# Two rows of the first modulation product move from VectorE to TensorE, and one quarter of its columns is finished alone

## The chip, the cores and the metric

The kernel runs on one core of one Trainium2 chip. The metric is device time in microseconds for one execution; a time quoted for a kernel is the median of its runs. TensorE multiplies, VectorE (DVE) and ScalarE (ACT) do elementwise work, GpSimd (POOL) helps, and SyncE (SP) only issues the transfers (DMAs) from HBM into on-chip memory. Every engine works through its own list in order and waits on semaphores for the others.

## What is computed

Two transformer blocks on 256 tokens of width 2048, all in 32-bit floats. The part that matters here is the very start of the first block: a vector `c` of length 2048 goes through silu and is multiplied by a 2048 x 12288 matrix; the first two pieces of 2048 columns of the product are the shift `sh1` and the scale `sc1`, which modulate the normalised input before the first large projection.

```python
c_act = jax.nn.silu(c)
mod = c_act @ w_ada[l] + b_ada[l]
sh1, sc1, gt1, sh2, sc2, gt2 = jnp.split(mod, 6, axis=-1)
h = modulate(rms_norm(x, g_mix[l]), sh1, sc1)      # h * (1 + sc1) + sh1
z = h @ w_in[l]
...
```

## The kernel before

Everything from `z = h @ w_in` on needs `sh1` and `sc1`, so the kernel begins with their product. It needs 2 x 2048 columns of `w_ada`, 2048 rows deep. The rows are cut into 16 tiles of 128 (`KT` = 16; a tile of 128 rows is called row kt here), one per transfer.

**Early part, columns 0 to 1535 of both halves (three quarters: EARLY = 3, NB = 512).** SyncE issues `early_piece(kt)` for kt = 0 to 15, each 128 x 3072 floats (1536 KB), into a ring of four slots (`SLOTS`), `ada0[:, kt % 4]`. The semaphore `ada0_in{slot}` tells of its landing. VectorE's `early_add(kt)` multiplies a piece by the 128 values of `c_act` of that row (one for each partition, `cact[:, kt]`) and adds it to the accumulator `acc0`; `ada0_sum` counts the adds, and SyncE waits for add kt - 4 before it refills a slot. After the 16th add TensorE sums over the partitions in `first_columns(kc)`, for each of the quarters kc = 0, 1, 2: eight products of a 128 x 128 block of `acc0` as the stationary operand with one moving column of ones. This leaves the eight columns of `sh1` and `sc1` of the quarter in a PSUM bank `aux`. VectorE's `first_modulation(kc)` adds the biases and makes `sh_mix`, `gs_mix` (`gs_made`).

**Late part, the last quarter.** `late_piece(kt)` brings 128 x 1024 floats a row, `late_add(kt)` adds them to `acc1`, and `first_columns(3)` sums them, just before the last third of quarter 2 of the projection.

**The projection (phase A).** The weights `w_in` come in slabs of 1024 KB (`raw`, ring of four). Each is split twice, in halves numbered idx = 0, 1, ...: ScalarE writes the high part `whi` (L903), VectorE the low part `wlo` (L1367, `lo_made`). TensorE's `half()` then does 12 matmuls of 128x512 from them (L431 to L433), with `act_hi` and `act_lo`, the high and low parts of the modulated input. ScalarE makes `act_hi` and VectorE `act_lo` (`tt_lo`) for two tiles at a time: `first_high` and `first_affine`/`first_low` for quarter 0, and `first_pair`/`first_low` for quarters 1 and 2. The order in phase A is, for each quarter kc = 0 to 3, three column groups g of two halves each. So halves 0 and 1 are (kc 0, g 0), halves 2 and 3 (kc 0, g 1), halves 4 and 5 (kc 0, g 2), and half 16 is the first of (kc 2, g 2).

Each engine's order is written out by hand. ScalarE: split 0, `first_high` 0 and 1, splits 1 to 3, the four `first_pair` of quarters 1 and 2 (they wait for `gs_made` 2 and 3), splits 4 to 18. A split from number 4 on also waits for the half four before it. VectorE, after the adds: `first_modulation(0)`, affine, low and split for halves 0 and 1, `first_modulation(1)`, `first_modulation(2)`, splits 2 and 3, `late_add` 0 and 1, and then split idx and `late_add(idx - 2)` in turn for idx = 4 to 17, with `first_low` between them after idx 5, 6, 11 and 12. SyncE: the 16 early pieces (the input `x` between the fourth and the fifth), four slabs, eight late pieces, then slabs and late pieces in turn.

Of the kernel before, what the change touches and what calls it, by code (L numbers as in the profile page):

```python
# [5 lines left out]
P = 128  # L6
# [4 lines left out]
NB = 512  # L11
# [55 lines left out]
def build_program(nc, A, out):  # L67
# [182 lines left out]
    def _(sp):  # L250
# [32 lines left out]
        def early_piece(kt):  # L283

            if kt >= SLOTS:
                sp.wait_ge(sem("ada0_sum"), kt - SLOTS + 1)
            sp.dma_start(ada0[:, kt % SLOTS, :].rearrange("p (b n) -> p b n", b=2), w_first[kt * P:(kt + 1) * P, :, 0:EARLY * NB]
                         ).then_inc(sem(f"ada0_in{kt % SLOTS}"), 16)

        def late_piece(kt):  # L290

            slot, place = kt // 2 % SLOTS, kt % 2 * 2 * NB
            sp.wait_ge(sem("ada0_sum"), KT - SLOTS + slot + 1 if kt < 2 * SLOTS else KT + kt // 2 * 2 - 2 * SLOTS + 2)
            sp.dma_start(ada0[:, slot, place:place + 2 * NB].rearrange("p (b n) -> p b n", b=2), w_first[kt * P:(kt + 1) * P, :, EARLY * NB:D]
                         ).then_inc(sem(f"ada0_in{slot}"), 16)

# [124 lines left out]
    def _(pe):  # L421
# [78 lines left out]
            turn(X, g)  # L500
        pe.wait_ge(sem("tt_free"), KT // 2)

        def first_columns(kc):

            acc, c0 = (acc0, kc * NB) if kc < EARLY else (acc1, 0)
            if kc >= 2:
                pe.wait_ge(sem("gs_made"), kc - 1)
            for j in range(8):
                c = c0 + j % 4 * P
                m = pe.matmul(aux[kc % 2][:, j:j + 1], acc[:, j // 4, c:c + P], ones[:, 0:1], start=True, stop=True)  # L510
            m.then_inc(sem("ada0_T"), 1)

        pe.wait_ge(sem("ada0_sum"), KT)
        for kc in range(EARLY):
            first_columns(kc)
        for kc in range(4):
            for g in range(3):
                if (kc, g) == (EARLY - 1, 2):
                    pe.wait_ge(sem("ada0_sum"), 2 * KT)
                    first_columns(EARLY)  # L520
                for i in range(2):
                    if g == 0:
                        pe.wait_ge(sem("tt_lo"), 2 * kc + i + 1)
                    half(0, "A", 48, 6 * kc + 2 * g + i, g, 4 * kc + 2 * i, kc == 0 and i == 0, kc == 3 and i == 1,
                         banks=aux[2:4] if g == 2 else None)

        def project_ix():

# [825 lines left out]
    def _(dve):  # L1354
        pairs, affine, links = [0], [0], [0]

        def link(op):

            links[0] += 1
            op.then_inc(sem("dve_link"), 1)  # L1360
            dve.wait_ge(sem("dve_link"), links[0])
# [98 lines left out]
        link(dve.tensor_tensor(g_n0, g_n0, g_fin, ALU.mult))  # L1460
        dve.tensor_tensor(cact, c_col, csg, ALU.mult).then_inc(sem("cact_made"), 1)
        dve.wait_ge(sem("cact_made"), 1)
        dve.nop().then_inc(free1, 1)
        dve.wait_ge(free1, 1)
        dve.nop().then_inc(free1, 1)

        def early_add(kt):

            dve.wait_ge(sem(f"ada0_in{kt % SLOTS}"), 16 * (kt // SLOTS) + 16)
            acc, new = acc0[:].rearrange("p b n -> p (b n)"), ada0[:, kt % SLOTS, :]  # L1470
            if kt == 0:
                m = dve.tensor_scalar(acc, new, cact[:, kt:kt + 1], None, ALU.mult)
            else:
                dve.wait_ge(sem("ada0_sum"), kt)
                m = dve.scalar_tensor_tensor(acc, new, cact[:, kt:kt + 1], acc, ALU.mult, ALU.add)  # L1475
            m.then_inc(sem("ada0_sum"), 1)

        def late_add(kt):
# [4 lines left out]
            if kt == 0:  # L1483
                m = dve.tensor_scalar(acc, new, cact[:, kt:kt + 1], None, ALU.mult)
            else:
                dve.wait_ge(sem("ada0_sum"), KT + kt)
                m = dve.scalar_tensor_tensor(acc, new, cact[:, kt:kt + 1], acc, ALU.mult, ALU.add)
            m.then_inc(sem("ada0_sum"), 1)

        def first_modulation(kc):  # L1490

            c = slice(4 * kc, 4 * kc + 4)
            dve.wait_ge(sem("ada0_T"), kc + 1)
            dve.tensor_tensor(sh_mix[:, c], aux[kc % 2][:, 0:4], b_sh1[:, c], ALU.add)
            link(dve.tensor_tensor(gs_mix[:, c], aux[kc % 2][:, 4:8], b_sc1[:, c], ALU.add))
            dve.scalar_tensor_tensor(gs_mix[:, c], gs_mix[:, c], 1.0, g_mix[:, c], ALU.add, ALU.mult).then_inc(sem("gs_made"), 1)

        def first_affine(g):
# [8 lines left out]
            s = slice(2 * g, 2 * g + 2)  # L1507
            dve.tensor_tensor(lo[:, s, :], src, hi[:, s, :].bitcast(fp32), ALU.subtract).then_inc(sem("tt_lo"), 1)

        for kt in range(KT):  # L1510
            early_add(kt)
            if kt == 5:
                dve.wait_ge(sem("par_T"), 2)
# [755 lines left out]
```

## Time and profile before

| what | value |
|---|---|
| median of 3 runs | 2845.11 us (2838.48 to 2845.51) |
| the profiled execution | 2843.72 us |
| its span, first to last instruction | 2841.9 us |
| TensorE busy | 2707.1 us, 95% of the span |
| VectorE busy | 1809.9 us, 64% |
| ScalarE busy | 1293.5 us, 46% |
| HBM | 206 GB/s over the span |
| mean granted TensorE clock | 0.982 |

### The profile page before, as it was taken

Reading aid. Unit: us, or ns where it says so; the run is one execution under the profiler, and the core shown is the slowest. Engines: PE = TensorE matmul, PEld = TensorE weight load, DVE = VectorE, ACT = ScalarE, POOL = GpSimd, SP = SyncE. Lnnn points to the kernel's source line nnn. Section 1 sums busy time; section 2 is a strip of 40 time slices with the busy share of each in tenths; the row PEclk is TensorE's granted clock in tenths of the full one; section 3 lists DMA queues with packets and bytes.
Section 4 is the critical chain, followed back from the end, with each engine's and each line's share of the span. In section 5 each row is a group of like instructions: output and inputs, shape, how many; then the busy total and the mean of one; then the engine's idle time right before and its main releaser. Section 6 shows DMA issues by size and latency. Waiting matters only on the chain.

```text
span 2841.9 us, 33681 instructions
## 1 busy us (share of the span) xinstructions
PE 2707.1 (95%) x12235; PEld 2217.3 (78%) x12235; DVE 1809.9 (64%) x1981; ACT 1293.5 (46%) x1532; POOL 249.2 (9%) x202
## 2 busy tenths in 40 slices
PE   1899999999998999999999999989989999999999
PEld 0787887887786888888888887875778888888887
DVE  6867776877677666666667845666455555555554
ACT  1434554445435444444444644443444444444443
POOL 0000001000010000000112200023001111111110
PEclk9899999999999999999999999989999999999999
DMA  9977776666766666666655555540345555555554
GB/s 374 357 247 271 259 266 229 224 227 238 265 241 214 217 205 202 199 204 207 200 199 177 178 191 166 189 163 1 119 157 190 189 190 191 192 192 192 185 190 143
DMA packets 273439, 585.59 MB, mean 206 GB/s; under 512 B 14588, under 2 KB 17044, under 8 KB 272460
## 3 DMA queue, kind: packets, MB, share of 16 engines
q1 hardware_dynamic: 273356, 584.49, 60.8%
q8 instruction: 52, 0.85, 0.1%
q14 instruction: 31, 0.25, 0.0%
HBM read 582.27 MB, written 2.11 MB: 206 GB/s over the span
## 4 chain that ended last, share of the span: by engine, by line
PE 89%; DVE 4%; DMA 3%; issue 1%; ACT 1%; SPq 0%; POOL 0%; DVEq 0%; ACTq 0%; POOLq 0%
PE lin L431 28%; PE lin L433 27%; PE lin L432 27%; DMA sb_ada<-in_w_ada_dram 2%; DMA sb_raw<-in_w_in_dram 1%; DVE sb_acc L1475 1%; PE aux L461 1%; DVE sb_wlo L1367 1%; PE aux L872 1%; PE aux L690 1%; ACT sb_whi L903 1%; DMA sb_raw<-in_w_gate_dram 1%; PE aux L838 0%; PE aux L510 0%; PE aux L701 0%
## 5 line engine op out<-in xcount | busy, mean ns | idle before, releaser
L1367 DVE TENSOR_TENSOR sb_wlo<-sb_raw,sb_whi 128x1024 fp32r<-128x1024 f32 x896 | 1102.0, 1234 | 856.5 <-ACT sb_whi L903 855.2
L903 ACT ACTIVATE sb_whi<-sb_raw 128x1024 fp32r<-128x1024 f32 x896 | 946.9, 1060 | 1276.6 <-PE lin L433 1174.1
L431 PE MATMUL lin<-sb_whi,sb_act_hi 128*128 128x512 f32 x2848 | 1129.0, 396 | 10.9 <-DVE sb_act_lo L1678 4.9
L433 PE MATMUL lin<-sb_whi,sb_act_lo 128*128 128x512 f32 x2848 | 1114.6, 391 | 0.0
L432 PE MATMUL lin<-sb_wlo,sb_act_hi 128*128 128x512 f32 x2848 | 1113.7, 391 | 0.0
L431 PEld LDWEIGHTS lin<-sb_whi,sb_act_hi 128*128 128x128 f32 x2848 | 538.4, 189 | 127.6 <-issue 11.2
L433 PEld LDWEIGHTS lin<-sb_whi,sb_act_lo 128*128 128x128 f32 x2848 | 537.4, 189 | 113.8
L432 PEld LDWEIGHTS lin<-sb_wlo,sb_act_hi 128*128 128x128 f32 x2848 | 538.6, 189 | 108.7 <-issue 0.5
L431 PE MATMUL lin<-sb_whi,sb_hid_hi 128*128 128x512 f32 x704 | 275.3, 391 | 0.0
L433 PE MATMUL lin<-sb_whi,sb_hid_lo 128*128 128x512 f32 x704 | 274.2, 389 | 0.0
L432 PE MATMUL lin<-sb_wlo,sb_hid_hi 128*128 128x512 f32 x704 | 274.1, 389 | 0.0
L433 PEld LDWEIGHTS lin<-sb_whi,sb_hid_lo 128*128 128x128 f32 x704 | 132.2, 188 | 27.5
L432 PEld LDWEIGHTS lin<-sb_wlo,sb_hid_hi 128*128 128x128 f32 x704 | 132.2, 188 | 27.0
L431 PEld LDWEIGHTS lin<-sb_whi,sb_hid_hi 128*128 128x128 f32 x704 | 132.2, 188 | 26.9
L1384 DVE SCALAR_TENSOR_TENSOR sb_ada_acc<-sb_ada_in,sb_small,sb_ada_acc 128x1024 f32<-128x1024 f32 x90 | 115.9, 1288 | 0.0
L2158 POOL TENSOR_TENSOR sb_yacc<-sb_yacc,sb_dstage 128x512 f32<-128x512 f32 x36 | 54.7, 1518 | 589.2 <-ACT sb_dstage L917 589.2
L2158 POOL TENSOR_TENSOR sb_x<-sb_x,sb_dstage 128x512 f32<-128x512 f32 x36 | 63.6, 1767 | 336.2 <-ACT sb_dstage L917 336.2
L1475 DVE SCALAR_TENSOR_TENSOR sb_acc<-sb_ada,sb_small,sb_acc 128x3072 f32<-128x3072 f32 x15 | 51.2, 3416 | 10.8 <-DMA sb_ada<-in_w_ada_dram 10.2
L1771 DVE SCALAR_TENSOR_TENSOR sb_cacc<-sb_gpad,sb_par,sb_cacc 128x256 f32<-128x256 f32 x88 | 48.1, 587 | 5.7 <-DVE sb_cacc L1771 1.4
L838 PEld LDWEIGHTS aux<-sb_gm 128*128 128x128 f32 x192 | 28.2, 223 | 21.3 <-DVE sb_gm L2000 16.1
L2164 POOL TENSOR_TENSOR sb_ubuf<-sb_ubuf,sb_cacc 128x512 f32<-128x512 f32 x11 | 19.0, 1731 | 279.0 <-ACT sb_ubuf L917 279.0
L2206 POOL TENSOR_TENSOR sb_ge<-sb_gb 128x256 f32<-128x256 f32 x24 | 17.5, 731 | 294.7 <-PE lin L433 262.6
(317 smaller groups left out, 1575.2 us busy)
## 6 DMA issues: line engine op xcount, KB each, us to landing
sb_raw<-in_w_in_dram SPq DMA_DIRECT2D x88, 1024.0 KB, 6.6
sb_raw<-in_ffn_w_gu_dram SPq DMA_DIRECT2D x88, 1024.0 KB, 5.0
sb_ada_in<-in_w_ada_dram SPq DMA_DIRECT2D x128, 512.0 KB, 4.0
sb_raw<-in_gla_w_in_dram SPq DMA_DIRECT2D x48, 1024.0 KB, 5.1
sb_raw<-in_w_gate_dram SPq DMA_DIRECT2D x44, 1024.0 KB, 5.2
sb_raw<-in_w_up_dram SPq DMA_DIRECT2D x44, 1024.0 KB, 5.2
sb_raw<-in_w_down_dram SPq DMA_DIRECT2D x44, 1024.0 KB, 5.5
sb_raw<-in_ffn_w_down_dram SPq DMA_DIRECT2D x44, 1024.0 KB, 5.0
```

The costliest lines, as they stand in the source:

```text
L431: pe.matmul(o, x_hi[:, kt + q, t], whi[:, w], start=first and q == 0, stop=False)
L432: pe.matmul(o, x_hi[:, kt + q, t], wlo[:, w], start=False, stop=False)
L433: m = pe.matmul(o, x_lo[:, kt + q, t], whi[:, w], start=False, stop=last and q == 1)
L461: m = pe.transpose(aux[n % 4][:, q * S + tb * P:q * S + (tb + 1) * P], src[:, tb, (2 * g + q) * P:(2 * g + q + 1) * P], ident)
L690: m = pe.transpose(aux[f // 2][:, f % 2 * S + tb * P:f % 2 * S + (tb + 1) * P], src[:, tb, f * P:(f + 1) * P], ident)
L872: m = pe.matmul(o, gq[:, h % 2, c, e, :], sts[:, c, e, :], start=False, stop=c == cs[-1] and e == 1)
L903: act.activation(whi[:, idx % RING * HALF:(idx % RING + 1) * HALF], raw[:, idx // 2 % RING, idx % 2 * HALF:(idx % 2 + 1) * HALF], ACT.Copy ...
L1367: dve.tensor_tensor(wlo[:, c], raw[:, idx // 2 % RING, idx % 2 * HALF:(idx % 2 + 1) * HALF], whi[:, c].bitcast(fp32), ALU.subtract).then_i ...
L1384: dve.scalar_tensor_tensor(acc[:, c], ada_in[:, half, :], cact[:, ds(kt, 1)], acc[:, c], ALU.mult, ALU.add).then_inc(sem("ada_sum"), 1)
L1475: m = dve.scalar_tensor_tensor(acc, new, cact[:, kt:kt + 1], acc, ALU.mult, ALU.add)
L1771: m = dve.scalar_tensor_tensor(cacc[:, f, :], gpad[:, f, 2 - k:2 - k + S], col(w, f), cacc[:, f, :], ALU.mult, ALU.add)
L2158: pool.tensor_tensor(y[:, 0, s], y[:, 0, s], dstage[:, c % 2, :], ALU.add).then_inc(sem("dstage_free"), 1)
```

## The change

TensorE takes rows 11 and 13 of the early part directly (`PE_ROWS`): the piece itself is the stationary operand and `c_act` of the row the moving column, and the result is accumulated in the PSUM bank of each quarter (`row_products`, 24 products a row). Row 15 is divided: quarter 0 goes to TensorE in the same way, and quarters 1 and 2 stay with VectorE. VectorE's adds over three quarters are now those of the 13 other rows. The sums over `acc0` in `first_columns` are added to what the rows left in the bank. Each bank (now `aux` 0, 1, 2 for quarters 0, 1, 2) is first cleared by a product with eight columns of zeros.

`first_columns(1)` and `first_columns(2)` no longer stand ahead of the projection but behind its halves 0 and 1, and the halves of (kc 0, g 2) wait for `gs_made` 3. A slot that TensorE reads is given back by TensorE (`ada0_pe`), so SyncE waits for TensorE's row 11 before it issues piece 15, for row 13 before late pieces 2 and 3, and for row 15 by both engines before late pieces 6 and 7.

```diff
+PE_ROWS = (11, 13)
+DVE_ROWS = tuple(_n for _n in range(KT) if _n not in PE_ROWS)
...
+    def piece_used(engine, kt):
+
+        if kt in DVE_ROWS:
+            engine.wait_ge(sem("ada0_sum"), DVE_ROWS.index(kt) + 1)
+        if kt in PE_ROWS or kt == KT - 1:
+            engine.wait_ge(sem("ada0_pe"), 1 + (PE_ROWS + (KT - 1,)).index(kt))
...
             if kt >= SLOTS:
-                sp.wait_ge(sem("ada0_sum"), kt - SLOTS + 1)
+                piece_used(sp, kt - SLOTS)
...
+        col_bank = lambda kc: aux[(0, 1, 2, 0)[kc]]
+
+        def row_products(kt, kc, first=False):
+
+            if first:
+                pe.matmul(col_bank(kc)[:, 0:8], ident, zeros, start=True, stop=False)
+            pe.wait_ge(sem(f"ada0_in{kt % SLOTS}"), 16 * (kt // SLOTS) + 16)
+            for j in range(8):
+                c = j // 4 * EARLY * NB + kc * NB + j % 4 * P
+                m = pe.matmul(col_bank(kc)[:, j:j + 1], ada0[:, kt % SLOTS, c:c + P], cact[:, kt:kt + 1], start=False, stop=False)
+            return m
+
         def first_columns(kc):
 
             acc, c0 = (acc0, kc * NB) if kc < EARLY else (acc1, 0)
-            if kc >= 2:
-                pe.wait_ge(sem("gs_made"), kc - 1)
+            pe.wait_ge(sem("ada0_sum"), len(DVE_ROWS) + KT if kc == EARLY else len(DVE_ROWS) - (kc == 0))
...
-        pe.wait_ge(sem("ada0_sum"), KT)
-        for kc in range(EARLY):
-            first_columns(kc)
+        for n, kt in enumerate(PE_ROWS):
+            for kc in range(EARLY):
+                m = row_products(kt, kc, n == 0)
+            m.then_inc(sem("ada0_pe"), 1)
+        row_products(KT - 1, 0).then_inc(sem("ada0_pe"), 1)
+        first_columns(0)
         for kc in range(4):
             for g in range(3):
+                if (kc, g) == (0, 2):
+                    pe.wait_ge(sem("gs_made"), 3)
                 if (kc, g) == (EARLY - 1, 2):
-                    pe.wait_ge(sem("ada0_sum"), 2 * KT)
                     first_columns(EARLY)
...
+                if (kc, g) == (0, 0):
+                    first_columns(1)
+                    first_columns(2)
...
+            if kt == KT - 1:
+                acc, new = (t.rearrange("p (b n) -> p b n", b=2)[:, :, NB:EARLY * NB] for t in (acc, new))
...
-        for kt in range(KT):
+        for kt in DVE_ROWS:
             early_add(kt)
```

On TensorE, at the end of the opening transposes (L461) and ahead of the first half of the projection, before. `acc_57` is `acc0`, `ada_56` the ring `ada0`, and `con` holds the identity and the ones:

```order
L461 MATMUL aux<-sb_con,sb_x 128x128 x3
L510 MATMUL aux<-sb_con,sb_acc_57 128x1 [waits ada0_sum,tt_free]
L510 MATMUL aux<-sb_con,sb_acc_57 128x1 x15
L510 MATMUL aux<-sb_con,sb_acc_57 128x1 [waits gs_made]
L510 MATMUL aux<-sb_con,sb_acc_57 128x1 x7
L431 MATMUL lin<-sb_whi,sb_act_hi 128x512 [waits lo_made,tt_lo]
```

The end of the same stretch in the changed kernel (L525 is `row_products`, L534 `first_columns`, L444 the first matmul of a half):

```order
L525 MATMUL aux<-sb_small,sb_ada_56 128x1 [waits ada0_in1]
L525 MATMUL aux<-sb_small,sb_ada_56 128x1 x7
L525 MATMUL aux<-sb_small,sb_ada_56 128x1 [waits ada0_in3]
L525 MATMUL aux<-sb_small,sb_ada_56 128x1 x7
L534 MATMUL aux<-sb_con,sb_acc_57 128x1 [waits ada0_sum]
L534 MATMUL aux<-sb_con,sb_acc_57 128x1 x7
L444 MATMUL lin<-sb_whi,sb_act_hi 128x512 [waits lo_made,tt_lo]
```

Of the 24 products of `first_columns` ahead of the first half eight are left, behind 56 products of rows 11, 13 and 15 (of which the fence shows the last 16); the other 16 stand behind halves 0 and 1.

On SyncE, from the early pieces to the second slab that waits, before:

```order
L287 DMA sb_ada_56<-in_w_ada_dram 128x2x1536 [waits ada0_sum] x12
L255 DMA sb_raw<-in_w_in_dram 128x4x512 x4
L294 DMA sb_ada_56<-in_w_ada_dram 128x2x512 [waits ada0_sum] x8
L255 DMA sb_raw<-in_w_in_dram 128x4x512 [waits lo_made]
L294 DMA sb_ada_56<-in_w_ada_dram 128x2x512 [waits ada0_sum] x2
```

and in the changed kernel:

```order
L297 DMA sb_ada_56<-in_w_ada_dram 128x2x1536 [waits ada0_sum] x11
L297 DMA sb_ada_56<-in_w_ada_dram 128x2x1536 [waits ada0_pe]
L265 DMA sb_raw<-in_w_in_dram 128x4x512 x4
L307 DMA sb_ada_56<-in_w_ada_dram 128x2x512 [waits ada0_sum] x2
L307 DMA sb_ada_56<-in_w_ada_dram 128x2x512 [waits ada0_pe] x2
L307 DMA sb_ada_56<-in_w_ada_dram 128x2x512 [waits ada0_sum] x2
L307 DMA sb_ada_56<-in_w_ada_dram 128x2x512 [waits ada0_pe,ada0_sum] x2
```

The transfers stand in the same order; the last early piece and four of the eight late pieces now wait for TensorE, and the four first slabs stand behind the first of these waits.

## Rows read from the trace of the kernel before

**Rows 1.** The chain that ended last, whole span, shares by engine and line.

```profile
PE 89%; DVE 4%; DMA 3%; issue 1%; ACT 1%; SPq 0%; POOL 0%; DVEq 0%; ACTq 0%; POOLq 0%
```

**Rows 2.** The same chain in order of time: start, duration, what.

```profile
61.41 3.43 DVE sb_acc L1475
64.85 10.94 DMA sb_ada<-in_w_ada_dram
75.81 3.43 DVE sb_acc L1475
79.38 10.37 PE aux L510 x48
89.75 0.64 PE lin L431
...
134.77 1.68 PE aux L510 x16
...
152.71 0.24 PE lin L433
153.03 1.07 ACT sb_whi L903
...
157.68 7.70 DMA sb_raw<-in_w_in_dram
```

**Rows 3.** Timeline, TensorE's transposes, VectorE's last adds: start, duration, group [idle before <-releaser].

```profile
51.79 5.21 PE L461 MATMUL aux<-sb_con,sb_x 128*128 128x128 f32 x32 [18.97 <-ACT sb_x L940]
...
72.03 3.42 DVE L1475 SCALAR_TENSOR_TENSOR sb_acc<-sb_ada,sb_small,sb_acc 128x3072 f32<-128x3072 f32 x1 [0.17 <-DMA sb_ada<-in_w_ada_dram]
75.81 3.42 DVE L1475 SCALAR_TENSOR_TENSOR sb_acc<-sb_ada,sb_small,sb_acc 128x3072 f32<-128x3072 f32 x1 [0.36 <-DMA sb_ada<-in_w_ada_dram]
```

**Rows 4.** Transfers of the early pieces: to landing in us, over all 16.

```profile
DMA to landing us min/median/max: 6.4/11.6/19.4
```

**Rows 5.** Windows: length, busy of PE, PEld, DVE, ACT, POOL (instructions), granted clock, DMA share, GB/s.

```profile
61.00:62.00 1.00, 0.00 (x0) 0.00 (x0) 0.90 (x2) 0.00 (x0) 0.00 (x0) 0.88 0.97 399
62.00:63.00 1.00, 0.00 (x0) 0.00 (x0) 1.00 (x1) 0.00 (x0) 0.00 (x0) 0.50 1.03 424
81.00:83.00 2.00, 2.00 (x12) 2.00 (x11) 0.04 (x1) 0.00 (x0) 0.00 (x0) 0.50 1.06 388
87.00:89.00 2.00, 2.00 (x11) 2.00 (x11) 1.97 (x5) 1.33 (x2) 0.00 (x0) 0.50 1.05 387
92.40:92.60 0.20, 0.20 (x2) 0.19 (x1) 0.20 (x2) 0.20 (x1) 0.00 (x0) 0.79 1.00 369
```

**Rows 6.** Timeline, from the first columns on: VectorE's first modulation, splits 0 and 2.

```profile
82.96 0.16 DVE L1494 TENSOR_TENSOR sb_small<-aux,sb_par 128x4 f32<-128x4 f32 x1 [3.73 <-PE aux L510]
...
85.22 1.22 DVE L1367 TENSOR_TENSOR sb_wlo<-sb_raw,sb_whi 128x1024 fp32r<-128x1024 f32 x1
...
90.13 2.35 DVE L1367 TENSOR_TENSOR sb_wlo<-sb_raw,sb_whi 128x1024 fp32r<-128x1024 f32 x2
```

**Rows 7.** Timeline, ScalarE: split 0, first pair, splits 4 to 7.

```profile
78.58 1.06 ACT L903 ACTIVATE sb_whi<-sb_raw 128x1024 fp32r<-128x1024 f32 x1 [20.73 <-DMA sb_raw<-in_w_in_dram]
...
89.33 1.09 ACT L994 ACTIVATE sb_xT<-sb_xT,sb_small 128x256 f32<-128x256 f32 x2 [0.99 <-DVE sb_small L1496]
...
95.93 1.99 ACT L903 ACTIVATE sb_whi<-sb_raw 128x1024 fp32r<-128x1024 f32 x2
...
102.23 1.06 ACT L903 ACTIVATE sb_whi<-sb_raw 128x1024 fp32r<-128x1024 f32 x1 [1.66 <-PE lin L433]
```

**Rows 8.** Timeline, VectorE: split 4, late adds, splits 16 and 17.

```profile
97.01 1.23 DVE L1367 TENSOR_TENSOR sb_wlo<-sb_raw,sb_whi 128x1024 fp32r<-128x1024 f32 x1 [2.46 <-ACT sb_whi L903]
...
127.80 1.23 DVE L1367 TENSOR_TENSOR sb_wlo<-sb_raw,sb_whi 128x1024 fp32r<-128x1024 f32 x1 [0.30 <-ACT sb_whi L903]
...
130.52 1.23 DVE L1367 TENSOR_TENSOR sb_wlo<-sb_raw,sb_whi 128x1024 fp32r<-128x1024 f32 x1 [0.30 <-ACT sb_whi L903]
131.66 1.28 DVE L1487 SCALAR_TENSOR_TENSOR sb_acc<-sb_ada,sb_small,sb_acc 128x1024 f32<-128x1024 f32 x1
```

More of the change, by code:

```diff
@@ L216, in build_program @@
     conv_w1, conv_w2, gla_b, g_fin = par3[:, 0:44], par3[:, 44:88], par3[:, 88:96], par3[:, 96:112]
+    zeros = small[:, 184:192]
     sq_x, sq_g = small[:, 164:172], small[:, 172:180]
@@ L292, in late_piece @@
             slot, place = kt // 2 % SLOTS, kt % 2 * 2 * NB
-            sp.wait_ge(sem("ada0_sum"), KT - SLOTS + slot + 1 if kt < 2 * SLOTS else KT + kt // 2 * 2 - 2 * SLOTS + 2)
+            if kt < 2 * SLOTS:
+                piece_used(sp, KT - SLOTS + slot)
+            else:
+                sp.wait_ge(sem("ada0_sum"), len(DVE_ROWS) + kt // 2 * 2 - 2 * SLOTS + 2)
             sp.dma_start(ada0[:, slot, place:place + 2 * NB].rearrange("p (b n) -> p b n", b=2), w_first[kt * P:(kt + 1) * P, :, EARLY * NB:D]
@@ L501, in _ @@
         pe.wait_ge(sem("tt_free"), KT // 2)
+        col_bank = lambda kc: aux[(0, 1, 2, 0)[kc]]
[7 more added lines that the diff above has]
+            return m
         def first_columns(kc):
             acc, c0 = (acc0, kc * NB) if kc < EARLY else (acc1, 0)
-            if kc >= 2:
-                pe.wait_ge(sem("gs_made"), kc - 1)
+            pe.wait_ge(sem("ada0_sum"), len(DVE_ROWS) + KT if kc == EARLY else len(DVE_ROWS) - (kc == 0))
             for j in range(8):
                 c = c0 + j % 4 * P
-                m = pe.matmul(aux[kc % 2][:, j:j + 1], acc[:, j // 4, c:c + P], ones[:, 0:1], start=True, stop=True)
+                m = pe.matmul(col_bank(kc)[:, j:j + 1], acc[:, j // 4, c:c + P], ones[:, 0:1], start=kc == EARLY, stop=kc == EARLY or j == 7)
             m.then_inc(sem("ada0_T"), 1)
-        pe.wait_ge(sem("ada0_sum"), KT)
-        for kc in range(EARLY):
-            first_columns(kc)
+        for n, kt in enumerate(PE_ROWS):
[4 more added lines that the diff above has]
+        first_columns(0)
         for kc in range(4):
             for g in range(3):
+                if (kc, g) == (0, 2):
+                    pe.wait_ge(sem("gs_made"), 3)
                 if (kc, g) == (EARLY - 1, 2):
-                    pe.wait_ge(sem("ada0_sum"), 2 * KT)
                     first_columns(EARLY)
@@ L1462, in _ @@
         dve.wait_ge(sem("cact_made"), 1)
+        link(dve.memset(zeros, 0.0))
         dve.nop().then_inc(free1, 1)
@@ L1473, in early_add @@
             else:
-                dve.wait_ge(sem("ada0_sum"), kt)
+                dve.wait_ge(sem("ada0_sum"), DVE_ROWS.index(kt))
                 m = dve.scalar_tensor_tensor(acc, new, cact[:, kt:kt + 1], acc, ALU.mult, ALU.add)
@@ L1485, in late_add @@
             else:
-                dve.wait_ge(sem("ada0_sum"), KT + kt)
+                dve.wait_ge(sem("ada0_sum"), len(DVE_ROWS) + kt)
                 m = dve.scalar_tensor_tensor(acc, new, cact[:, kt:kt + 1], acc, ALU.mult, ALU.add)
@@ L1493, in first_modulation @@
             dve.wait_ge(sem("ada0_T"), kc + 1)
-            dve.tensor_tensor(sh_mix[:, c], aux[kc % 2][:, 0:4], b_sh1[:, c], ALU.add)
-            link(dve.tensor_tensor(gs_mix[:, c], aux[kc % 2][:, 4:8], b_sc1[:, c], ALU.add))
+            dve.tensor_tensor(sh_mix[:, c], aux[(0, 1, 2, 0)[kc]][:, 0:4], b_sh1[:, c], ALU.add)
+            link(dve.tensor_tensor(gs_mix[:, c], aux[(0, 1, 2, 0)[kc]][:, 4:8], b_sc1[:, c], ALU.add))
             dve.scalar_tensor_tensor(gs_mix[:, c], gs_mix[:, c], 1.0, g_mix[:, c], ALU.add, ALU.mult).then_inc(sem("gs_made"), 1)
```

## Prediction

> **What bounds the kernel now.** I read the chain that ended last first, by its shares and then in order of time, then the timelines of VectorE, ScalarE and TensorE around the place of the change, and the windows for the granted clock. The shares say that TensorE is the kernel's bound: 89% of the chain [rows 1]. The change lies in the part where it is not. Up to 75.8 us the chain runs through the early pieces and VectorE's adds, then through one add of 3.43, then through the 24 products of `first_columns` (10.37 us, 48 records), and from 89.75 on it is matmuls [rows 2]. At 152.71 it leaves TensorE for ScalarE, and from there it comes to a transfer at 157.68, each step released by the one before, so what TensorE is late there, the rest is late too [rows 2].
>
> Two things are to be seen in the rows. First, at the end of the early part the transfers set the pace, not VectorE: its last two adds waited for their pieces (0.17 and 0.36 us), and began 3.78 us apart, while an add takes 3.42 [rows 3]. The chain says the same: piece 15 was issued at 64.85, when VectorE was through with row 11, and landed 10.94 us later [rows 2], where the quickest early piece took 6.4 [rows 4]; the rest is queue. So taking rows from VectorE brings no piece earlier. What can be won is behind the last landing at 75.8: one add, and the order of the columns.
>
> Second, the clock. TensorE's last work before the columns ended at 57.0 [rows 3]; the granted clock fell at 61.8 (0.88 in the window 61 to 62) and was 0.50 from 62 on. It stayed there all through the columns: 0.50 in 81 to 83 and in 87 to 89, with TensorE and its weight load busy for 2.00 of 2.00 us in each, and rose only at 92.5 (0.79 in 92.4 to 92.6), 2.7 us after the 128x512 matmuls had begun at 89.75 [rows 5, 2]. One record of a one-column product costs 10.37 / 48 = 0.216 us at the low level; at the full one, where quarter 3's columns stand between matmuls, 1.68 / 16 = 0.105 [rows 2]. The changed kernel has more than twice as many such products ahead of the projection, so this is the row that decides.
>
> **The rows on TensorE.** I take 3.76 us a piece (the two adds say 3.78; 1536 KB at the 399 and 424 GB/s of two windows are 3.94 and 3.71 [rows 5]). Piece 15 lands at 75.8, so piece 13 at 68.3 and piece 11 at 60.75. TensorE is free at 60.75 (its last transposes ended at 57.0).
> - Row 11: 24 products are 48 records, and three clearing products 6 more: 54. About 1.1 us still fall into the full clock, 10 records at 0.105; the other 44 cost 9.5. End: 71.3.
> - Row 13: it has landed. 48 records, 10.37. End: 81.7. VectorE would have been done with it at about 72.
> - Row 15, quarter 0: 16 records, 3.46. End: 85.2.
> - `first_columns(0)`: 3.46. End: 88.6. Its adds are over by 75.5 (piece 14 lands at 72.0, one add of 3.42).
> Before, quarter 0's columns ended at 79.38 + 3.46 = 82.84. They come 5.8 us later.
>
> **To the first half.** From these columns to the end of split 0 on VectorE it took 85.22 + 1.22 - 82.84 = 3.6 us [rows 6], and the same steps follow now. Half 0 starts at 92.3 instead of 89.75: 2.6 late, since columns 1 and 2, which filled that time before, have been moved away.
>
> **Where columns 1 and 2 went.** Before, half 2 started at about 96.7: ScalarE's split 7, at 102.23, was released by the end of half 3 [rows 7], less two halves of 2.72 (12 records, 0.227 each). So halves 0 and 1 took 7.0 us with a clock that was low for 2.7. I take the same for now: end at 99.3. Then 32 records at the full clock, 3.4: 102.7. Then a new wait: VectorE must take in quarter 2's columns before splits 2 and 3, by its list. Before, the columns ended at 89.75 and split 2 at about 90.13 + 1.2 [rows 6]: 1.6 us, hidden before by half 0, now bare. Half 2 starts at 104.3, 7.5 late.
>
> **What is late next.** ScalarE's `first_pair` work for quarters 1 and 2 starts on `gs_made` 2, before at 89.33 [rows 7]. Quarter 1's columns now end at 99.3 + 1.7 = 101.0, and with 0.5 for the modulation it starts at 101.5: 12.2 late. Splits 4 and 5 stand behind it. VectorE's split 4 moves from 97.01 [rows 8] to 109.2 and ends at 110.4. Half 4 wants it; before, it started at 102.2, with 4 us in hand. Now TensorE would be there at 104.3 + 5.4 = 109.7 and waits 0.7: start at 110.4, 8.3 late.
>
> From split 4 on VectorE has no idle time before 127.5, where it first waits again for ScalarE [rows 8]; those 30.5 us hold 12 splits with a late add each and four `first_low` of about 0.6, so a pair takes 2.34, where a half takes 2.72 (its splits 16 and 17, which wait for TensorE by way of ScalarE, are 2.72 apart [rows 8]). It carries its 12.2 us along. By halves this is covered (split 15 done at about 138.5, half 15 wanted at 140.4), but `first_columns(3)` wants the last late add. Without its short waits before (0.30 each) this add would have ended at 132.2; now it ends at 144.4. TensorE is there at 134.8 + 8.3 = 143.1, waits 1.4 us and starts at 144.5: **9.7 us late** against the 134.77 of before [rows 2].
>
> **Edits that I cost at nothing.** The clearing of `zeros` on VectorE lies ahead of the first piece. VectorE's two whole adds less, and row 15's third less, free it only for waits. Piece 15 is issued at 71.3 instead of 64.85; with the 6.4 us of an empty queue [rows 4] it lands at 77.7, 1.9 late, and the slabs behind it too. TensorE comes to row 15 at 81.7, and split 0 (ScalarE 78.58 before [rows 7]) is wanted at 88.6, so some 7 us cover it. The late pieces wait for row 13 (81.7) and row 15 (85.2); their first add is now at about 105.
>
> **The sum.** +2.6 (half 0) +4.9 (columns in the way 3.4, the wait behind them 1.6, less rounding) +0.8 (half 4) +1.4 (last late add) = +9.7 on the profiled execution's 2843.7: 2853.4. The median of the runs was 2845.1, which would give 2854.8; the lowest run 2838.5, so the runs scatter by 7. I say **2854**. Below 0.3%, 8.5 us, a measurement of this kernel can hardly tell a difference from none; the sum stands at that line.
>
> **A rule against this sum.** In these rows one-column products at the low level did not raise the clock in 10.4 us of unbroken work [rows 5]. The Trainium skill ("TensorE: Matmul & The Clock Gate", section "What's actually happening") says that "the default state is throttled, and activity releases the throttle". By that, 30 us of products would run at the full level, and the time would be that of rival 1 below. The rows of this case disagree for this kind of product.
>
> **Rivals.**
> 1. *The clock holds or rises during the rows.* It is still full when row 11 begins, which never happened to the columns of before; against it stand the 10.4 us at 0.50. Every record is 0.105: row 11 ends at 66.4, row 13 at 73.3, row 15's quarter at 77.5, the columns at 79.2, half 0 starts at 82.9 and half 2 at 93.4. But quarter 1's `gs_made` comes at 90.6, 1.3 later than before, split 4 and the late adds with it: half 4 at 99.6, and the last add ends at 133.5, so the columns of quarter 3 start at 133.6 against 134.8. Outcome: -1.2, 2842.5. This is the rival on the other side, not slower, and it also shows how little the edit could gain. It decides if the products of row 13 cost under about 0.13.
> 2. *The clock falls later than at 61.8, after row 11.* Row 11 ends at 66.4, row 13 starts with its landing at 68.3 and ends at 78.6: 3.1 earlier from there on. +6.6, 2850.3.
> 3. *The blocked queue is not covered.* SyncE stands behind TensorE's rows, so the slabs and late pieces come late, and the late adds wait for data: the 1.9 us of piece 15, and as much again at each of the two further waits, on top of the sum: +12 to +16, 2856 to 2860.
> 4. *VectorE's adds were the bound, and the change wins a whole add and more.* The largest gain that I can make is rival 1 with quarter 1's path free: half 2 3.3 earlier. No row supports over 8.5.
>
> **How the numbers follow.** The likeliest case 0.70 (its own range 2850 to 2858: the start of row 11, 2 us of clock at the first halves either way, the scatter of the runs), rival 1 0.14, rival 2 0.10, rival 3 0.05, rival 4 0.01. The range 2842 to 2859 takes in rivals 1 and 2, the lower part of 3 and the scatter. Slower by over 0.3%: two thirds of the likeliest and rival 3, 0.51. Faster: 0.04. Within: 0.45.
>
> **What the profile would show.** Row 13's 48 records in about 10.4 us at 0.50 (5.0 would be rival 1); half 0 at 92 rather than 89.75; a wait of TensorE for VectorE's split of 1.6 us after columns 2, one below 1 us ahead of half 4, one of 1.4 us ahead of quarter 3's columns at about 144; from there the same chain. VectorE idle from 78 to 88. The prediction is wrong if the first halves start before 90, or if the 9.7 us at 144 are not there at the end.

## The result and the profile after

The changed kernel takes 2855.53 us (median of 7 runs, 2852.96 to 2858.73) against 2843.65 us for the one before (7 runs). The ratio is 1.0042, with a 95% interval from 1.0032 to 1.0052: 11.9 us slower, 9 to 15 by the interval. The profiled execution has a span of 2853.7 us, against 2841.9 before. Forecast were +9.7 us and 2854.

The chain of waits of the changed kernel, in order of time (start, duration, what), where before it had [rows 2]:

```profile
49.03 11.60 DMA sb_ada<-in_w_ada_dram
60.63 0.04 issue
60.67 3.58 PE aux L525 x16
64.25 0.44 PE aux L521 x2
64.68 3.40 PE aux L525 x16
68.09 0.44 PE aux L521 x2
68.52 17.06 PE aux L525 x80
85.58 3.43 PE aux L534 x16
89.03 0.16 DVE sb_small L1528
...
92.66 0.76 PE lin L444
...
100.82 3.48 PE aux L534 x32
104.33 0.16 DVE sb_small L1528
...
104.76 1.14 DVE sb_wlo L1398
...
105.94 0.79 PE lin L444
...
114.32 0.23 PE aux L444
...
146.96 1.68 PE aux L534 x16
...
164.90 0.24 PE lin L446
165.23 1.07 ACT sb_whi L934
```

The reader is to see that from 60.67 to 89.0 the chain is one run of one-column products on TensorE: L525 is `row_products`, L521 the clearing, L534 `first_columns`. Before, the chain ran through transfers and VectorE there. Halves 2 and 3 are the stretch from 105.94 to 114.32. At 164.90, ScalarE's split that stood at 153.03 in [rows 2] stands at 165.23, 12.2 us late; the end of the span is 11.8 late.

VectorE's timeline (start, duration, group, idle before) shows that the work taken from it is idle time now:

```profile
64.43 3.42 DVE L1509 SCALAR_TENSOR_TENSOR sb_acc<-sb_ada,sb_small,sb_acc 128x3072 f32<-128x3072 f32 x1 [3.23 <-DMA sb_ada<-in_w_ada_dram]
71.94 3.42 DVE L1509 SCALAR_TENSOR_TENSOR sb_acc<-sb_ada,sb_small,sb_acc 128x3072 f32<-128x3072 f32 x1 [4.09 <-DMA sb_ada<-in_w_ada_dram]
78.34 2.35 DVE L1509 SCALAR_TENSOR_TENSOR sb_acc<-sb_ada,sb_small,sb_acc 128x2048 f32<-128x2048 f32 x1 [2.99 <-DMA sb_ada<-in_w_ada_dram]
89.03 0.16 DVE L1528 TENSOR_TENSOR sb_small<-aux,sb_par 128x4 f32<-128x4 f32 x1 [8.34 <-PE aux L534]
```

In [rows 3] the last two adds had waited 0.17 and 0.36 us for their pieces; here three adds wait 3 to 4 us, and the first modulation waits 8.34 us for TensorE. Row 14's add starts at 71.94 where it was 72.03: no piece came earlier.

The granted clock, in windows of 1 us (length, PE, PEld, DVE, ACT, POOL, clock, DMA share, GB/s):

```profile
60.00:61.00 1.00, 0.33 (x2) 0.33 (x2) 1.00 (x1) 0.00 (x0) 0.00 (x0) 0.69 1.01 418
61.00:62.00 1.00, 1.00 (x7) 1.00 (x6) 0.20 (x1) 0.00 (x0) 0.00 (x0) 0.50 1.03 424
...
72.00:73.00 1.00, 1.00 (x6) 1.00 (x6) 1.00 (x1) 0.00 (x0) 0.00 (x0) 0.50 0.22 25
...
97.00:98.00 1.00, 1.00 (x4) 0.74 (x3) 0.00 (x0) 0.00 (x0) 0.00 (x0) 0.54 1.05 387
98.00:99.00 1.00, 1.00 (x6) 0.83 (x5) 0.00 (x0) 0.00 (x0) 0.00 (x0) 1.00 1.06 389
...
104.00:105.00 1.00, 0.29 (x3) 0.20 (x2) 0.64 (x4) 0.97 (x3) 0.00 (x0) 0.87 0.00 0
105.00:106.00 1.00, 0.06 (x1) 0.06 (x1) 1.00 (x2) 0.97 (x3) 0.00 (x0) 0.50 0.00 0
...
111.00:112.00 1.00, 1.00 (x5) 0.79 (x4) 1.00 (x2) 1.00 (x2) 0.00 (x0) 0.71 0.93 332
```

It was low through all of the rows, rose only at 97.9, 5.3 us after half 0 had begun (2.7 before, [rows 5]), and fell a second time at 104.7, until 111.6. That second fall is what the forecast did not have. The row of 72 to 73 shows the other side of the queue: 25 GB/s, since SyncE had waited for TensorE's row 11 (its longest wait there):

```profile
SPq L297 <- PE aux L525: 10.3, 1, 10.3
```

A second silence of the transfers is longer: 0 GB/s in every window from 103 to 110, where the kernel before moved 387. SyncE stood in a wait of 13.7 us for VectorE's second late add, which ended at 109.1. Behind 105.94 TensorE has no wait up to 150, so this did not reach its time in this stage.

The whole loss up to quarter 3's columns can be written down along TensorE's list: half 0 at 92.66 instead of 89.75, 2.9; halves 0 and 1 in 8.2 us instead of 7.0, 1.2; the columns of quarters 1 and 2, 3.5; the wait for VectorE behind them, 1.6; halves 2 and 3 in 8.4 us instead of 5.4, 2.9. Together 12.1, and 146.96 less 134.77 is 12.2. This says where TensorE's time went, not what each item would give back alone, since another path ran close beside it:

```profile
103.00 1.09 ACT L1025 ACTIVATE sb_xT<-sb_xT,sb_small 128x256 f32<-128x256 f32 x2 [8.59 <-DVE sb_small L1530]
...
144.52 1.29 DVE L1521 SCALAR_TENSOR_TENSOR sb_acc<-sb_ada,sb_small,sb_acc 128x1024 f32<-128x1024 f32 x1
```

The first line is ScalarE's `first_pair`, late by 13.7 us against 89.33 in [rows 7]. From split 4 on VectorE has no idle time, and its last late add, which quarter 3's columns need, ends at 145.81. So without the second fall those columns could have begun at most 1.2 us earlier than at 146.96: the fall cost 2.9 at half 4, but no more than 1.2 at quarter 3's columns.

### The profile page after: what moved, and what is told of

It reads as the page before. It is cut to its first block, busy times and chain, and to the rows that moved or that the text cites. A ratio compares the mean times of both kernels' runs of the same rounds, so it can differ in the third digit from the quotient of the medians.

```text
span 2853.7 us, 33915 instructions
## 1 busy us (share of the span) xinstructions
PE 2735.3 (96%) x12353; PEld 2243.7 (79%) x12353; DVE 1802.2 (63%) x1980; ACT 1293.7 (45%) x1532; POOL 248.4 (9%) x202
## 4 chain that ended last, share of the span: by engine, by line
PE 90%; DMA 3%; DVE 3%; issue 1%; ACT 1%; SPq 0%; POOL 0%; DVEq 0%; ACTq 0%; POOLq 0%
PE lin L444 28%; PE lin L446 27%; PE lin L445 27%; DMA sb_ada<-in_w_ada_dram 2%; DMA sb_raw<-in_w_in_dram 1%; DVE sb_wlo L1398 1%; PE aux L525 1%; PE aux L474 1%; PE aux L903 1%; PE aux L721 1%; ACT sb_whi L934 1%; DMA sb_raw<-in_w_gate_dram 0%; PE aux L869 0%; DVE sb_gm L2034 0%; PE aux L732 0%
## 5 line engine op out<-in xcount | busy, mean ns | idle before, releaser
L444 PE MATMUL lin<-sb_whi,sb_act_hi 128*128 128x512 f32 x2848 | 1130.9, 397 | 14.9 <-DVE sb_wlo L1398 8.8
L444 PEld LDWEIGHTS lin<-sb_whi,sb_act_hi 128*128 128x128 f32 x2848 | 539.5, 189 | 131.6 <-issue 14.8
L444 PE MATMUL lin<-sb_whi,sb_hid_hi 128*128 128x512 f32 x704 | 275.2, 391 | 0.0
L444 PEld LDWEIGHTS lin<-sb_whi,sb_hid_hi 128*128 128x128 f32 x704 | 132.2, 188 | 27.0
L1509 DVE SCALAR_TENSOR_TENSOR sb_acc<-sb_ada,sb_small,sb_acc 128x3072 f32<-128x3072 f32 (+1 forms) x13 | 43.3, 3334 | 20.0 <-DMA sb_ada<-in_w_ada_dram 19.8
```

Source lines behind the costliest of these rows:

```text
L444: pe.matmul(o, x_hi[:, kt + q, t], whi[:, w], start=first and q == 0, stop=False)
```

## The experiments

The theory: TensorE's one-column products run at the low clock and lie on the path; what they end late, and what the new place of the columns of quarters 1 and 2 adds, is late to the end. The rivals: that the new place of the columns is a gain and the rows cost all, that the rows fit into idle time, and that the second fall of the clock is the main cost. The last one is out by the add that ended at 145.81: the fall can be at most 1.2 of the 12.2. Beside each ratio stands the place at which the columns of quarter 3 start in the trace, used as the milestone of the first stage (134.8 before, 147.0 changed). A milestone comes from one execution, and so carries the instant at which the clock happened to rise; a difference of 1 us between two of them is not to be read as an effect. Ratios are against the kernel before, in us at 2843.

### One half of the change at a time

The order alone, without rows on TensorE:

```diff
-PE_ROWS = (11, 13)
+PE_ROWS = ()
...
-        row_products(KT - 1, 0).then_inc(sem("ada0_pe"), 1)
         first_columns(0)
```

> The order alone: TensorE takes no row (all 16 stay with VectorE, row 15 whole), but the columns of quarters 1 and 2 stand behind halves 0 and 1, as in the changed kernel. Theory (the place of the columns costs by itself): half 0 starts near 86.5 instead of 89.75, but ScalarE's first pair, which waits for quarter 1's columns, starts 7 us late, VectorE's late adds with it, and the sum is +3 to +6 us against the kernel before. Rival (the order only moves 3.5 us of columns out of a wait, and the loss is all in the rows): -3 to 0 us.

Measured: 1.0018 (1.0009 to 1.0027), +5.1 us; milestone 141.3, +6.5. This is in the theory's range, and the rival is out. TensorE's timeline (start, duration, group, idle before):

```profile
79.23 3.54 PE L532 MATMUL aux<-sb_con,sb_acc 128*128 128x1 f32 x16 [22.29 <-DVE sb_acc L1500]
86.44 0.76 PE L442 MATMUL lin<-sb_whi,sb_act_hi 128*128 128x512 f32 x1 [3.67 <-DVE sb_wlo L1391]
94.83 3.63 PE L532 MATMUL aux<-sb_con,sb_acc 128*128 128x1 f32 x32
100.11 0.79 PE L442 MATMUL lin<-sb_whi,sb_act_hi 128*128 128x512 f32 x1 [1.65 <-DVE sb_wlo L1391]
```

Half 0 starts 3.3 us earlier than before, and half 2 at 100.1 instead of 96.7. The wait of 1.65 us is the one of the changed kernel, to the hundredth, and here too the clock fell in it (0.68 in 99 to 100), so that halves 2 and 3 took 8.5 us, up to 108.66. So the order by itself turns a lead of 3.3 into a loss of 6.5.

The rows alone, with row 15 whole on VectorE and all columns ahead of half 0:

```diff
-        row_products(KT - 1, 0).then_inc(sem("ada0_pe"), 1)
-        first_columns(0)
+        for kc in range(EARLY):
+            first_columns(kc)
...
-                if (kc, g) == (0, 0):
-                    first_columns(1)
-                    first_columns(2)
```

> The rows alone: TensorE takes rows 11 and 13, row 15 stays whole with VectorE, and all 24 column products stand ahead of the projection as before. Theory (one-column products run at 0.216 us a record at the low clock): rows end near 82, columns near 92.4, half 0 starts 2.7 us late; +2.5 to +3.5 us. Rival (the rows fit in TensorE's idle time before 79.4): 0. Rival (rows themselves carry most of the 12 us): +8 or more.

Measured: 1.0003 (0.9994 to 1.0012), +0.9 us; milestone 138.0, +3.2. In the trace half 0 starts at 92.84, 3.1 late, as the theory has it, but only a part of it is seen in the time, and by the time alone the rival of 0 is not excluded. Where the other 2 us went is open; between 205 and 260 us TensorE waits here at other places than before.

The place of the columns undone, with rows 11, 13 and the quarter of row 15 kept (the same diff without the line on row 15):

> The changed kernel with the place of the columns undone: rows 11, 13 and the quarter of row 15 stay on TensorE, but all of first_columns stands ahead of half 0 again. Theory (prices add up: the rows with row 15 cost 6 us, the place 6): columns end near 95.9, half 0 starts there (+6.1), and the rest follows: +5 to +7 us against the kernel before, half of the changed kernel's loss. Rival (the place of the columns is a gain within the change, since it takes 7 us of low-clock columns out of the way): +10 or more.

Measured: 1.0021 (1.0012 to 1.0030), +6.0 us; milestone 141.0, +6.2. In the expected range, and half of the changed kernel's loss. The chain of products ends with all the columns at 94.8:

```profile
67.36 17.20 PE L525 MATMUL aux<-sb_small,sb_ada 128*128 128x1 f32 x80
84.43 10.38 PE L534 MATMUL aux<-sb_con,sb_acc 128*128 128x1 f32 x48
```

Going from kernel to kernel, the milestones give rows 11 and 13 +3.2, the quarter of row 15 +3.0 and the place of the columns +6.0. That these make 12.2 is only arithmetic, as each is the difference to the run before it. What tests it is the order alone, without any row: +6.5 at the milestone and +5.1 in time, where the place on top of the rows gives +6.0 and +5.9.

### The rows' length

Every second product of rows 11, 13 and 15 and of quarter 0's columns is left out, so that part of those sums is missing (the same is done in quarter 0's `first_columns`, not shown):

```diff
-            for j in range(8):
+            for j in range(0, 8, 2):
                 c = j // 4 * EARLY * NB + kc * NB + j % 4 * P
```

> The changed kernel with every second product of rows 11, 13 and 15 and of quarter 0's columns left out (4 of 8 each time; this part of the sums is missing from the result), so that the rows take at the low clock about what they would take in full at the full clock. Theory (the time follows the end of quarter 0's columns one for one, and that end follows the number of products): row 13 ends near 74, quarter 0's columns near 81 (piece 15 lands at 76 to 77), half 0 starts near 84.5 instead of 92.7, and the columns of quarter 3 near 139 instead of 147: +2 to +5 us against the kernel before. Still slower than before, by the place of columns 1 and 2. Rival (the length of the rows is not what costs): +9 or more.

Measured: 1.0002 (0.9993 to 1.0011), +0.6 us, below the range given; milestone 137.0, +2.2, inside it.

```profile
68.67 5.28 PE L525 MATMUL aux<-sb_small,sb_ada 128*128 128x1 f32 x24 [3.22 <-DMA sb_ada<-in_w_ada_dram]
76.79 1.87 PE L525 MATMUL aux<-sb_small,sb_ada 128*128 128x1 f32 x8 [2.83 <-DMA sb_ada<-in_w_ada_dram]
78.52 1.84 PE L534 MATMUL aux<-sb_con,sb_acc 128*128 128x1 f32 x8
84.03 0.76 PE L444 MATMUL lin<-sb_whi,sb_act_hi 128*128 128x512 f32 x1 [3.67 <-DVE sb_wlo L1398]
```

With half the products TensorE waits for pieces 13 and 15 (3.22 and 2.83 us); in the changed kernel it waited only for piece 11 (1.58). Half 0 starts at 84.0, 8.6 us before that of the changed kernel, and 11 us of the 12 are gone. VectorE is spared the same adds in both, so it is the length of the chain of products that decides.

The same rows, begun earlier:

```diff
-PE_ROWS = (11, 13)
+PE_ROWS = (10, 12)
```

> The changed kernel with rows 10 and 12 on TensorE instead of 11 and 13. Theory (TensorE's rows are a chain of products without a gap, so it counts when the chain can begin): row 10 has landed when the transposes end, the chain begins 2 us earlier (58.7 instead of 60.7) and ends 2 us earlier: half 0 near 90.7, -2 us against the changed kernel. Piece 14 is then issued only when row 10 is done, near 69.5, and piece 15 behind it: they land near 76 and 80, still ahead of TensorE. Rival (the blocked queue costs): the end of the chain is set by a late piece, 0 or worse.

Measured: 1.0030 (1.0019 to 1.0041), +8.5 us; milestone 143.8, 3.1 less than the changed kernel. The chain begins at 59.0 and half 0 starts at 90.45, 2.2 earlier, as expected. Row 15 waited 0.42 us for its piece: the blocked queue is nearly at its limit there, but no more.

### The clock

Five products of 128x512 more in the kernel before, ahead of the columns:

```diff
+        pe.wait_ge(sem("ada0_sum"), KT - 2)
+        for n in range(5):
+            pe.matmul(lin[0][0][:], ident, con[:, 0:NB], start=True, stop=True)
         pe.wait_ge(sem("ada0_sum"), KT)
```

> The kernel before with five products of 128x512 more on TensorE (the identity with a constant, into a PSUM bank that is cleared later; no result uses them), started when row 13 has been added (about 71.9). Theory (the low clock is what makes the column products dear): the clock is at 1.00 by 79, a record costs 0.105, the 48 records take 5 us, half 0 starts near 84.8: -5 to -6.5 us. Rival (one-column products cost 0.216 whatever the level here, or the clock falls again at once): +1 to -1 us.

Measured: 0.9992 (0.9982 to 1.0001), -2.3 us, not told from none; milestone 133.25, -1.5. The windows:

```profile
75.00:76.00 1.00, 1.00 (x3) 0.29 (x2) 0.62 (x2) 0.00 (x0) 0.00 (x0) 0.73 1.04 387
...
81.00:82.00 1.00, 1.00 (x11) 1.00 (x10) 0.72 (x5) 0.33 (x1) 0.00 (x0) 1.00 1.07 393
82.00:83.00 1.00, 1.00 (x8) 1.00 (x8) 0.54 (x3) 1.00 (x3) 0.00 (x0) 0.68 1.05 385
83.00:84.00 1.00, 1.00 (x6) 1.00 (x6) 1.00 (x2) 1.00 (x3) 0.00 (x0) 0.50 1.02 377
```

The 128x512 products raised the clock at 75.5, and the columns then ran at full speed from 79.2, but the clock fell at 82.4, while TensorE was at one-column products without a gap. All 48 records took 7.4 us instead of 10.4, and half 0 started 3.0 us earlier; but the clock was low again and came back only at 92.6, so halves 0 and 1 took back half of it. The theory was right on the price and wrong in the hope that the clock would stay: in these runs it never rose in such products, and here it fell in them.

The changed kernel with one 128x512 product behind each eight of the rows and three ahead of them:

```diff
+        for n in range(3):
+            spare()
...
                 m = row_products(kt, kc, n == 0)
+                if kc < EARLY - 1:
+                    spare()
             m.then_inc(sem("ada0_pe"), 1)
+            spare()
         row_products(KT - 1, 0).then_inc(sem("ada0_pe"), 1)
+        spare()
```

> The changed kernel with spare products of 128x512 on TensorE: three behind the transposes and one behind each eight products of rows 11, 13 and 15 (ten in all, results unused). Theory (the low clock is what makes the rows late): if this mixture holds the clock at 1.00, eight products take 1.7 us and a spare one 0.85, row 13 ends near 76 instead of 82, the columns of quarter 0 near 80 instead of 89, half 0 starts near 84 instead of 92.7, and of the 12 us some 10 to 12 are gone: -1 to +2 us against the kernel before. Rival (the clock falls all the same): each spare product costs 1.7 us, rows end near 95, +20 us or more. Rival (the rows do not decide, the place of columns 1 and 2 does): the clock holds, but +6 or more is left.

Measured: 1.0063 (1.0049 to 1.0077), +17.9 us; milestone 150.2. The theory failed: the clock held only through row 11.

```profile
66.85 1.93 PE L525 MATMUL aux<-sb_small,sb_ada 128*128 128x1 f32 x16
68.64 1.10 PE L538 MATMUL lin<-sb_con 128*128 128x512 f32 x2
69.58 3.21 PE L525 MATMUL aux<-sb_small,sb_ada 128*128 128x1 f32 x16
72.65 2.05 PE L538 MATMUL lin<-sb_con 128*128 128x512 f32 x2
74.50 3.41 PE L525 MATMUL aux<-sb_small,sb_ada 128*128 128x1 f32 x16
```

Up to 69.6 eight products took 1.8 us, as at the full clock; the clock fell at 69.8, in the midst of this unbroken mixture, and the same eight took 3.2 to 3.4 and each spare product twice as much. So this mixture did not keep the clock, and rival 1 of the prediction was not to be had this way. A part of it is seen all the same: row 11 with its three spare products was done at 69.6, 2.3 us earlier than without them in the changed kernel.

### Behind halves 0 and 1

Two products of 128x512 in the wait behind the moved columns:

```diff
                     first_columns(2)
+                    for n in range(2):
+                        pe.matmul(lin[1][0][:], ident, con[:, 0:NB], start=True, stop=True)
```

> The changed kernel with two products of 128x512 more, of the identity with a constant, in the wait of TensorE behind the columns of quarters 1 and 2 (no result uses them). In the changed kernel the granted clock fell there a second time (at 104.9) and halves 2 and 3 took 8.4 us instead of 5.4. Theory (the second fall costs 3 us, but part of it covered the wait for the last late add): the clock stays at 1.00, half 4 starts 2 to 3 us earlier, then a wait of 1 us or more for the last late add shows ahead of quarter 3's columns; these start at 145.7 to 146.2 instead of 147.0: -0.7 to -1.5 us against the changed kernel. Rival (the second fall carries its full price to the end): -2.5 to -3 us. Rival (the products do not hold the clock): +0.5.

Measured: 1.0037 (1.0024 to 1.0051), +10.5 us; milestone 146.1, 0.9 less than the changed kernel, by other steps than expected. In this run the clock fell at 102.0, in the columns and ahead of the spare products, so these did not hold anything (they took 3.8 us); it rose again at 108.8 instead of 111.6. The price of the second fall was not isolated by this; the bound of 1.2 us above stands for it.

```profile
92.37 0.77 PE L444 MATMUL lin<-sb_whi,sb_act_hi 128*128 128x512 f32 x1 [3.67 <-DVE sb_wlo L1400]
...
99.25 4.31 PE L534 MATMUL aux<-sb_con,sb_acc 128*128 128x1 f32 x32
```

The two lines show something else. Up to the columns behind halves 0 and 1 this run has the changed kernel's instructions, yet those halves took 7.0 us and not 8.2, since the clock rose at 95.2, 2.8 us after half 0 had begun, where it was 5.3 in the changed kernel. So these 1.2 us vary from one execution to another and are not fixed by the change.

VectorE's splits 2 and 3 ahead of the two modulations:

```diff
-        first_modulation(1)
-        first_modulation(2)
         split(0, "A", 48, 2)
         split(0, "A", 48, 3)
+        first_modulation(1)
+        first_modulation(2)
```

> The changed kernel with VectorE's splits 2 and 3 ahead of the two modulations that wait for the columns behind halves 0 and 1. Theory (TensorE's wait of 1.65 us ahead of half 2 is VectorE's list order): the wait is gone, half 2 starts at 104.3; the clock falls in or behind the columns all the same, so halves 2 and 3 are still slow: -1.5 to -2 us against the changed kernel, +10 against the one before. Rival (with the wait gone the clock stays, 4.6 us, but ScalarE's split 4 takes over at 111.9): -2.4 at half 4. Rival (the wait is made up for at the late adds): 0.

Measured: 1.0039 (1.0025 to 1.0053), +11.1 us; milestone 146.1, 0.9 less than the changed kernel. Of the 1.65 us of wait 1.6 are gone (half 2 at 104.4), and the low clock ended 3.4 us earlier. Most of that came back at two other places:

```profile
112.28 0.47 PE L444 MATMUL aux<-sb_whi,sb_act_hi 128*128 128x512 f32 x1 [0.58 <-DVE sb_wlo L1398]
...
146.09 1.95 PE L534 MATMUL aux<-sb_con,sb_acc 128*128 128x1 f32 x16 [0.85 <-DVE sb_acc L1521]
```

These are the two waits of the forecast, for split 4 ahead of half 4 (forecast 0.7) and for the last late add (forecast 1.4). In the changed kernel neither shows, since TensorE came to both places later still. So the late start of ScalarE's `first_pair` (103.0 instead of 89.33 in [rows 7]) sets a floor just below what the changed kernel has, as the last late add at 145.81 showed there.

### What can be won

VectorE's add of row 15 in two parts, in the kernel before:

```diff
+                for c in (slice(0, NB), slice(NB, EARLY * NB)):
+                    a, w = (t.rearrange("p (b n) -> p b n", b=2)[:, :, c] for t in (acc, new))
+                    m = dve.scalar_tensor_tensor(a, w, cact[:, kt:kt + 1], a, ALU.mult, ALU.add)
+                    if c.start == 0:
+                        m.then_inc(sem("ada0_q0"), 1)
...
-        pe.wait_ge(sem("ada0_sum"), KT)
+        pe.wait_ge(sem("ada0_q0"), 1)
```

> The kernel before, but VectorE adds quarter 0 of row 15 alone first (one add of 128x1024, then one of 128x2048), and the columns of quarter 0 wait for that part only; no row on TensorE, order of columns as before. Theory (behind the last landing at 75.8 only the one add is to be won): columns start near 77.1 instead of 79.4, everything 2.2 us earlier: -2.3 us. Rival (the slabs or the late adds bound the projection's start): 0.

Measured: 0.9995 (0.9986 to 1.0004), -1.4 us, not told from none; the columns start at 77.12 instead of 79.38, milestone 132.8, -2.0.

Both together, with five and with four spare products:

> The kernel before with VectorE's add of row 15 in two parts, quarter 0 first, and five spare products of 128x512 on TensorE from row 13's add on. Theory (what can be won lies behind the last landing: the order of the one add and the clock of the columns): columns start near 77.1, the clock falls once more behind them as it did with the spare products alone (at 82.4), half 0 starts near 84.5 to 85: -4 to -5 us. Rival (the two gains overlap, ScalarE's and VectorE's chain to half 0 takes 3.7 us from quarter 0's columns in any case and then halves 0 and 1 run at the low clock): -2 to -3 us.

> As the run with both VectorE's add of row 15 in two parts and spare products ahead of the columns, but with four spare products instead of five: in that run the five ended at 78.6, when the columns of quarter 0 could have started at 77.1. Theory: columns start at 77.1 to 77.8, 1 us earlier, half 0 near 83 to 83.5, -1 us more: -4 to -5 us against the kernel before in the trace at quarter 3's columns, ratio about 0.9985. Rival (fewer spare products leave the clock low when the columns start): the columns cost 10 us again, -2 us.

Measured: 0.9991 (0.9982 to 1.0000), -2.6 us, milestone 130.9, and 0.9989 (0.9980 to 0.9998), -3.1 us, milestone 130.0. With four, TensorE's timeline is this:

```profile
71.90 5.38 PE L515 MATMUL lin<-sb_con 128*128 128x512 f32 x8 [14.99 <-DVE sb_acc L1480]
77.11 1.92 PE L510 MATMUL aux<-sb_con,sb_acc 128*128 128x1 f32 x16
79.35 4.45 PE L510 MATMUL aux<-sb_con,sb_acc 128*128 128x1 f32 x32 [0.32 <-DVE sb_acc L1485]
83.66 0.77 PE L431 MATMUL lin<-sb_whi,sb_act_hi 128*128 128x512 f32 x1
```

Half 0 starts at 83.7, 6 us earlier than before. The milestone is 4.8 us earlier, since halves 0 and 1 now run at the low clock for longer. These two are the fastest of the versions tried and not told apart from each other; the second is 0.11% below the kernel before, with an interval that barely leaves out no difference. Both finish quarter 0 alone and first, as the change does, but put no row on TensorE.

## Why the prediction was right in direction and size, and where a step missed

- **Transfers set the pace, VectorE's relief brings nothing.** Shown: row 14's add at 71.94 against 72.03, and waits of 3 to 4 us in place of the two adds.
- **The rows run at the low clock.** Shown: row 11 began at 60.67 and ended at about 71.9 (forecast 71.3), row 13 at about 82.2 (81.7), quarter 0's columns at 89.0 (88.6). Rival 1 is out by this trace; two runs say more: the clock fell in unbroken one-column products (82.4), and even in a mixture with larger ones (69.8). The Trainium skill's rule ("TensorE: Matmul & The Clock Gate", section "What's actually happening"), that activity releases the throttle, fits the 128x512 products of the changed kernel (rise at 97.9), but not its one-column products: 28 us of them at 0.50.
- **Half 0, 2.6 late.** Measured 2.9. Rival 2 (+6.6) is out with it: the clock fell at 60.4, 0.3 us before row 11 began. The forecast had it fall at 61.8 and 1.1 us of row 11 at the full clock; that row ended 0.6 later than forecast.
- **From half 0 to half 2, +4.9.** Measured +6.3. The columns (3.5) and the new wait (1.65, forecast 1.6) were as forecast; mis-sized was "I take the same for now" for halves 0 and 1: 8.2 us instead of 7.0, since the clock rose 5.3 us after half 0's start instead of 2.7. As the run with two products behind the moved columns shows (2.8), this differs between executions; the forecast allowed 2 us of clock there either way.
- **Halves 2 and 3 at their full pace.** This step failed. The clock fell a second time at 104.7, 0.4 us into the wait behind the columns, and the two halves took 8.4 us instead of 5.4. The wait was not needed for it: with VectorE's list turned round there was none and the clock fell at 104.7 too, and with two products behind the columns it fell within them (102.0). The order alone, without any row on TensorE, did the same (8.5). The path had a floor close below, though: of these 2.9 us at most 1.2 count at quarter 3's columns.
- **The waits ahead of half 4 and for the last late add, +0.8 and +1.4.** Neither is there in the changed kernel; the run with VectorE's list turned round brought both up, with 0.58 and 0.85. They were real floors, but not added to the 2.9 of the second fall: they lay under it. The last late add ended at 145.8 where the forecast had 144.4, since `first_pair` began at 103.0 and not at 101.5 (0.3 of half 0, 1.2 of halves 0 and 1); TensorE came 1.2 later still. Forecast to here 9.7, measured 12.2.
- **The number.** The time of 2854 is nearer to the measured 2855.5 than the loss of 9.7 is to 11.9, because it was set between 2853.4 and 2854.8, and the second of these stands on a median before of 2845.1 that came out as 2843.7. And a fall of the clock that the sum lacked took the place of two waits that it had. That much of the agreement is luck.
- **All of it at the end.** 12.2 us at the milestone and 11.8 at the end of the span; for the smaller shifts of the experiments it is less clean: +3.2 became +0.9 and +2.2 became +0.6 in the time, with intervals of 2.6 us to either side.
- **The blocked queue (rival 3).** Piece 15 was issued at 72.0 and its add began at 78.34, 2.5 us late against a forecast of 1.9; TensorE came to it at 82.2, so it cost nothing. With rows 10 and 12 it cost 0.42 us.

## What to carry to other kernels

Before work is moved to an engine that looks idle, price it at the level at which that engine will run there, and as one chain from its first possible start: here 112 records of one column cost 24 us, on an engine with 22 us of idle time, of which 18.7 lay behind the landing of the first piece that it was given. An engine whose inputs come at the transfers' pace gains nothing from fewer inputs; only what stands behind the last landing counts. There, the run with row 15's add in two parts let the columns begin 2.3 us earlier, though its end was not told from the kernel before. Work that is moved out of a wait into a stretch of dense matmuls costs its full length, and one-column products there may cost the clock as well. And before a loss is added to a sum, look for the next path behind it: here it left 1.2 of 2.9.

## What the runs showed of the hardware that was not expected

One-column products on TensorE, each with a full 128x128 weight load, did not keep the granted clock at 1.00 although they followed each other without a gap: it fell at 82.4, after they had begun at 79.2, and at 69.8 in a mixture of eight such products (1.8 us) to one of 128x512 (1.0 us) that had gone on since 58.3. In the changed kernel the clock fell twice within 45 us: it was at 0.50 from 60.4 to 97.9 and again from 104.7 to 111.6, the second time after 3.5 us of one-column products and 0.4 us of a wait. With the same instructions up to there, it rose 2.8 us after half 0's start in one execution and 5.3 in another.
